# A ring of 18 weight pieces instead of 17, six pieces loaded among the branch granules, two by halves, and the opening gather done pair by pair

### Which function is being tuned?

```python
merged = (gates[..., 0, :] * (o_r @ w_br_ret) + gates[..., 1, :] * (o_f @ w_br_fox)
          + gates[..., 2, :] * (o_m @ w_br_mem))
x = x + merged @ w_out
return x + hier_moe(rmsnorm(x, g_norm2), ...)
...
for g in range(N_GROUPS):
    a = jnp.einsum('td,edf->tef', t, w_g[g])
    u = jnp.einsum('td,edf->tef', t, w_u[g])
    out = out + jnp.einsum('tef,efd->td', jax.nn.silu(a) * u * comb[:, g, :, None], w_d[g])
```

### What does the change do?

The ring gets an 18th buffer where the activations, `back` and the scratch rows lay; the activations of a pair go from two buffers to one, in dead constants. The buffers are renumbered, and the gates' slots with them, so that pieces 0 to 5 lie in memory that is free earlier: they are issued one behind each granule of the last three branch chunks, and the load of x for the residual follows them. Pieces 18 and 19 come in column halves, each half issued when `gu` of pair 0 has read it. The first gather is split in two of 128 columns, one for pair 0 ahead of `gu`, one for pair 1 behind it, and its `pick` is split likewise. In later pairs the copy of hT stands ahead of the copies of the gathered columns on DVE. Some semaphores are shared to make room for the new one.

```diff
-RAW_SLOTS, PART_SLOTS, PIECES = 4, 3, 17
+RAW_SLOTS, PART_SLOTS, PIECES = 4, 3, 18
...
+    plain("pick_half", 0, 0)
     s.append(("compact_low", 0, 1, 1, None))
-    plain("info", 1)
-    plain("pick", 0)
-    for j, bank in enumerate((5, 6, 2, 3)):
-        step("gather", 0, j, bank)
+    for j in range(2):
+        step("gather_half", 0, j, 5 + j)
+    plain("pick_half", 0, 1)
+    plain("weights", 0)
     for p in range(PAIRS):
         g, pl = divmod(p, 4)
         more = g + 1 < NG
         step("gu", p, 0, 2 + p % 2)
         if p == 0:
-            plain("weights", 0)
             plain("info", 2)
+            for j in range(2):
+                step("gather_half", 1, j, 5 + j)
             step("rows", 0, 0, 7)
...
-        if pl < 2 or more:
+        gathers = pl < 2 or more
+        if gathers:
             q = 2 * g + 1 + pl // 2
+            outs = []
             for j in range(2 * (pl % 2), 2 * (pl % 2) + 2):
+                outs.append(("gather_out", q, j, ring[0], None))
                 ring_step("gather", q, j)
+            plain("hT_out", p)
+            s.extend(outs)
         if p:
             plain("scatter", p - 1, 0)
-        plain("hT_out", p)
+        if not gathers:
+            plain("hT_out", p)
         if p:
             plain("scatter", p - 1, 1)
...
-        o_piece = [o_z + 8 * KB * i for i in range(12)] + [o_raw + (16 + 8 * i) * KB for i in range(3)] + [o_h + (8 + 8 * i) * KB for i in range(2)]
+        o_piece = [o_z + 8 * KB * i for i in (9, 10, 11, 4, 5, 3, 0, 1, 2, 6, 7, 8)] + [o_raw + (16 + 8 * i) * KB for i in range(3)] + [o_h + (8 + 8 * i) * KB for i in range(2)] + [o_ot]
...
-        act_g = at("act_g", [P, 2, DE], o_ot)
-        act_h = at("act_h", [P, 2, DE], o_ot + 2 * KB)
-        act_T = at("act_T", [P, 2, 256], o_ot + 4 * KB)
-        back = at("back", [P, 2, P], o_ot + 6 * KB, F32R)
-        back_a = at("back_a", [P, P], o_ot + 7 * KB)
-        back_b = at("back_b", [P, P], o_ot + 7 * KB + 512)
+        behind_const2 = (CONST["ownbatch"][0] + N_CONST2 + 7) // 8 * 8
+        assert behind_const2 + 3 * DE <= CONST["rev4"][0]
+        act_g, act_h, act_T = (at(name, [P, DE], o_const + 4 * (behind_const2 + DE * i)) for i, name in enumerate(("act_g", "act_h", "act_T")))
+        back = at("back", [P, 2, P], o_ot + 10 * KB, F32R)
+        back_a = at("back_a", [P, P], o_const + 4 * CONST["upper"][0])
+        back_b = logc
...
+            pe.wait_ge(piece_in[c % PIECES], 16 * (c // PIECES + 1 + (c >= PIECES and c % PIECES < 2)))
...
-        Z_OF = {C_RQK: 0, C_RV: 1, C_RG: 2, C_FQ: 3, C_FK: 4, C_FV: 5, C_MQ: 6}
-        GATE_SLOT = [3, 4, 6, 0, 1, 2]
+        Z_OF = {C_FQ: 0, C_FK: 1, C_RV: 2, C_RG: 3, C_RQK: 4, C_FV: 5, C_MQ: 6}
+        GATE_SLOT = [0, 1, 6, 4, 2, 3]
...
+        def xs_of(p, k):
+
+            if p < 2:
+                return (xs_odd if k // 4 else xs_even), 2 * p + k // 2 % 2 + 1
+            return (xs_odd if k // 2 % 2 else xs_even), 2 * (p // 2) + 2 + k // 4 + 1
...
+                    early = i - FIRST[C_BR + 3] + 1
+                    if early == 5:
+                        sp.wait_ge(br_add, 6)
+                    if 1 <= early < 6:
+                        load_piece(early)
+                    elif early == 6:
+                        load(x2[:, :, :], io["xtok"], s_x2)
...
-                    load(x2[:, :, :], io["xtok"], s_x2)
+                    sp.wait_ge(br_add, 3)
+                    load_piece(0)
                 elif kind == "residual" and i == 0:
                     sp.wait_ge(mt_ready, 8)
-                    for c in range(12):
+                    for c in range(6, 12):
...
+                if c in (PIECES, PIECES + 1):
+                    if c == PIECES:
+                        for half in range(2):
+                            sp.wait_ge(gu_half, half + 1)
+                            cols = slice(1024 * half, 1024 * half + 1024)
+                            for b in (c, c + 1):
+                                part, e = b % 6 // 2, 2 * (b // 6) + b % 2
+                                load(piece[b % PIECES][:, cols], io["wexp"][e, :, 2048 * part + 1024 * half:2048 * part + 1024 * half + 1024], piece_in[b % PIECES])
+                elif c < 6 * PAIRS - 4:
...
+                elif what == "gather_half" and j == 0:
+                    act.wait_ge(gather_done, 2 * a + j + 1)
+                    for k in range(4):
+                        ins = act.activation(xs[:, 0, k, P * a:P * a + P], ps[:, bank, P * k:P * k + P], ACT.Copy, scale=gk[:, 16 + k:17 + k])
+                        if k % 2:
+                            ins.then_inc(xs_even, 1)
                 elif what == "silu":
                     act.wait_ge(gu_ready, a + 1)
-                    if a >= 2:
-                        act.wait_ge(h_ready, a - 1)
-                    act.activation(act_g[:, a % 2, :], ps[:, 2 + a % 2, 0:DE], ACT.Silu).then_inc(silu_ready, 1)
+                    if a:
+                        act.wait_ge(h_ready, a)
+                    act.activation(act_g[:, :], ps[:, 2 + a % 2, 0:DE], ACT.Silu).then_inc(silu_ready, 1)
...
+                elif what == "pick_half":
+                    dve.wait_ge(info_out, 2)
+                    cols = slice(P * j, P * j + P)
+                    chain(dve.tensor_scalar(pick[:, cols], cst2("iota1")[:, cols], r_mine[:, 0:1], None, ALU.is_equal))
+                    dve.scalar_tensor_tensor(pick[:, cols], cst2("iota1")[:, cols], r_mine[:, 1:2], pick[:, cols].bitcast(F32), ALU.is_equal, ALU.add).then_inc(pick_ready, 1)
+                elif what == "gather_half" and j == 1:
+                    dve.wait_ge(gather_done, 2 * a + j + 1)
+                    for k in range(4, KT):
+                        ins = dve.tensor_scalar(xs[:, 0, k, P * a:P * a + P], ps[:, bank, P * (k - 4):P * (k - 4) + P], gk[:, 16 + k:17 + k], None, ALU.mult)
+                        if k % 2:
+                            ins.then_inc(xs_odd, 1)
...
-                elif what == "gather" and j % 2 == 1:
+                elif what == "gather_out" and j % 2 == 1:
...
-                        dve.wait_ge(dn_ready, a - 1)
-                    dve.tensor_copy(act_T[:, a % 2, :], ps[:, 4, 0:256]).then_inc(hT_evac, 1)
+                    if a:
+                        dve.wait_ge(dn_ready, a)
+                    dve.tensor_copy(act_T[:, :], ps[:, 4, 0:256]).then_inc(hT_evac, 1)
...
+                elif what == "gather_half":
+                    pe.wait_ge(pick_ready, a + 1)
+                    pe.wait_ge(xg_lo_ready, j + 1)
+                    for k2 in range(4):
+                        k = 4 * j + k2
+                        for x in (xg_hi, xg_lo):
+                            ins = mm(ps[:, b0, P * k2:P * k2 + P], x[:, k * P:(k + 1) * P], pick[:, P * a:P * a + P], start=x is xg_hi, stop=x is xg_lo, **kw)
+                    ins.then_inc(gather_done, 1)
...
+                        if a == 0 and k == 1:
+                            ins.then_inc(gu_half, 1)
...
+                    else:
+                        pe.wait_ge(*xs_of(1, 3))
+                        pe.wait_ge(*xs_of(1, 7))
```

More of the change, by code:

```diff
@@ L273, in moe_schedule @@
     plain("slots", 0)
+    plain("info", 1)
+    plain("pick_half", 0, 0)
     s.append(("compact_low", 0, 1, 1, None))
-    plain("info", 1)
-    plain("pick", 0)
-    for j, bank in enumerate((5, 6, 2, 3)):
-        step("gather", 0, j, bank)
+    for j in range(2):
+        step("gather_half", 0, j, 5 + j)
+    plain("pick_half", 0, 1)
+    plain("weights", 0)
     for p in range(PAIRS):
@@ L520, in program @@
         rstd_ready, act_hi, act_lo, acc_evac, post_done, sq_ready, hr_ready, ff_ready = (sem(n) for n in ("rstd_ready", "act_hi", "act_lo", "acc_evac", "post_done", "sq_ready", "hr_ready", "ff_ready"))
-        zneg_ready, ln_ready, logf_ready, turn_ready, even_turned, odd_turned, sums_ready, sums_evac = (sem(n) for n in ("zneg_ready", "ln_ready", "logf_ready", "turn_ready", "even_turned", "odd_turned", "sums_ready", "sums_evac"))
-        fqs_psum, fqs_ready, qdup_ready, kmask_ready, ret_s, ret_m, ret_q, ret_o = (sem(n) for n in ("fqs_psum", "fqs_ready", "qdup_ready", "kmask_ready", "ret_s", "ret_m", "ret_q", "ret_o"))
-        ret_sq, ret_rows, ret_t, ret_te, st_ready, st_done, qb_ready = (sem(n) for n in ("ret_sq", "ret_rows", "ret_t", "ret_te", "st_ready", "st_done", "qb_ready"))
+        zneg_ready, ln_ready, logf_ready, turn_ready, even_turned, odd_turned, sums_fqs_ready, sums_evac = (sem(n) for n in ("zneg_ready", "ln_ready", "logf_ready", "turn_ready", "even_turned", "odd_turned", "sums_fqs_ready", "sums_evac"))
+        fqs_ready, qdup_ready, kmask_ready, ret_s, ret_m, ret_q, ret_o = (sem(n) for n in ("fqs_ready", "qdup_ready", "kmask_ready", "ret_s", "ret_m", "ret_q", "ret_o"))
+        ret_sq, ret_rows, ret_t, ret_te, st_ready, st_done, qb_tables_ready = (sem(n) for n in ("ret_sq", "ret_rows", "ret_t", "ret_te", "st_ready", "st_done", "qb_tables_ready"))
```

(81 more changed lines are left out.)

### What did one profiled run look like?

How to read it: one execution, slowest core, us unless ns; L and a number is a source line. 1 busy time by engine, 2 the same in 40 slices (tenths; PEclk the granted TensorE clock), 3 DMA queues, 4 the chain that set the end, 5 groups by cost and what they waited for, 6 DMA issues and landing times.

```text
span 658.4 us, 9386 instructions
## 1 busy us (share of the span) xinstructions
PE 629.8 (96%) x3493; PEld 419.7 (64%) x3493; DVE 347.8 (53%) x739; ACT 255.1 (39%) x483; POOL 125.6 (19%) x139
## 2 busy tenths in 40 slices
PE   5999999998999999999999999999999999999995
PEld 3887888877888776778777878754433443343431
DVE  4649347995357565754456754565433434324312
ACT  5673343336324555565944234332221212221200
POOL 0017525664000410010000010012301311210311
PEclk9999999999999999999999999999999999999999
DMA  8975432364222833203967379999999999999993
GB/s 321 398 279 184 149 130 96 115 215 169 89 73 97 296 129 128 98 33 130 347 216 290 110 270 429 393 368 383 428 426 425 428 427 423 428 427 426 426 419 117
DMA packets 35808, 176.67 MB, mean 268 GB/s; under 512 B 4224, under 2 KB 4496, under 8 KB 23088
## 3 DMA queue, kind: packets, MB, share of 16 engines
q1 hardware_dynamic: 32784, 164.87, 63.5%
q0 software_dynamic: 2976, 11.16, 4.7%
HBM read 167.48 MB, written 9.06 MB: 268 GB/s over the span
## 4 chain that ended last, share of the span: by engine, by line
PE 73%; issue 9%; ACT 5%; SPq 4%; DMA 4%; DVE 4%; POOL 0%; POOLq 0%; ACTq 0%; DVEq 0%
PE banks L1649 13%; PE banks L1651 13%; PE banks L1650 13%; PE banks L2013 12%; PE banks L2038 7%; SPq L822 4%; DMA piece<-in_wexp 4%; PE banks L1997 2%; ACT z L1100 1%; PE banks L1852 1%; ACT w_hi L980 1%; PE banks L1931 1%; PE banks L1818 1%; DVE xs L1417 1%; DVE act_T L1445 1%
## 5 line engine op out<-in xcount | busy, mean ns | idle before, releaser
L1214 DVE TENSOR_TENSOR w_lo<-raw,w_hi 128x1024 fp32r<-128x1024 f32 (+1 forms) x81 | 128.3, 1595 | 74.4 <-ACT w_hi L980 74.1
L1649 PE MATMUL banks<-w_hi,hT_hi 128*128 128x512 f32 x312 | 124.6, 399 | 2.4 <-ACT z L1007 1.8
L1651 PE MATMUL banks<-w_hi,hT_lo 128*128 128x512 f32 x312 | 121.7, 390 | 0.0
L1650 PE MATMUL banks<-w_lo,hT_hi 128*128 128x512 f32 x312 | 121.6, 390 | 0.0
L980 ACT ACTIVATE w_hi<-raw 128x1024 fp32r<-128x1024 f32 x79 | 83.5, 1057 | 90.8 <-PE banks L1651 86.3
L2013 PE MATMUL banks<-piece,xs 128*64 128x512 f32 x512 | 114.7, 593 | 1.2 <-DMA piece<-in_wexp 0.7
L2013 PEld LDWEIGHTS banks<-piece,xs 128*64 128x64 f32 x512 | 38.4, 137 | 73.5 <-issue 70.0
L1649 PEld LDWEIGHTS banks<-w_hi,hT_hi 128*128 128x128 f32 x312 | 58.6, 188 | 15.7 <-issue 3.0
L1651 PEld LDWEIGHTS banks<-w_hi,hT_lo 128*128 128x128 f32 x312 | 58.6, 188 | 12.6
L1650 PEld LDWEIGHTS banks<-w_lo,hT_hi 128*128 128x128 f32 x312 | 58.7, 188 | 11.2
L2038 PE MATMUL banks<-piece,act_T 128*64 128x512 f32 x256 | 58.5, 598 | 1.3 <-DVE act_T L1445 0.2
(11 more groups left out here) (345 smaller groups left out, 945.1 us busy)
## 6 DMA issues: line engine op xcount, KB each, us to landing
piece<-in_wexp SPq DMA_DIRECT2D x92, 1024.0 KB, 19.0
raw<-in_wstream SPq DMA_DIRECT2D x79, 512.0 KB, 4.0
foxc<-in_foxc POOLq DMA_DIRECT2D x8, 512.0 KB, 4.7
memv<-in_memc SPq DMA_DIRECT2D x8, 512.0 KB, 4.8
memk<-in_memc SPq DMA_DIRECT2D x8, 512.0 KB, 5.0
piece<-in_wexp SPq DMA_DIRECT2D x8, 512.0 KB, 21.0
xT<-in_xT SPq DMA_DIRECT2D x1, 1536.0 KB, 10.9
xtok<-in_xtok SPq DMA_DIRECT2D x1, 1536.0 KB, 8.0
```

The costliest lines, as they stand in the source:

```text
L1214: dve.tensor_tensor(w_lo[:, i % PART_SLOTS, cols], raw[:, i % RAW_SLOTS, cols], w_hi[:, i % PART_SLOTS, cols].bitcast(F32), ALU.subtract). ...
L1649: mm(out, xh, wh, start=start, stop=False, skip_group_check=True)
L1650: mm(out, xh, wl, start=False, stop=False, skip_group_check=True)
L1651: return mm(out, xl, wh, start=False, stop=stop, skip_group_check=True)
```

### How fast was the old version?

| | |
|---|---|
| time, median of 3 runs | 661.24 us (660.25 to 663.04) |
| profiled execution, its own time | 660.32 us |
| span of that execution | 658.4 us |
| PE busy | 629.8 us (96%) |
| DVE busy | 347.8 us (53%) |
| ACT busy | 255.1 us (39%) |
| DMA over the span | 176.67 MB, mean 268 GB/s |
| pieces | 92 issues of 1024 KB, median 19.0 us to landing; 8 of 512 KB, 21.0 us |
| raw granules | 79 issues of 512 KB, median 4.0 us to landing |

### What was predicted before the run?

The prediction took the stream of expert pieces to bound the end, with TensorE close behind. One more piece, 2.46 us, plus an earlier down of pair 0, 1.5 us, gave about 4.0 us less: 657.2 us, range 654.5 to 660.2.

### Did it help?

New time over old: 0.9956, so close to no change.

The changed kernel took 658.34 us (657.41 to 659.59, 9 runs) against 661.24 us (660.25 to 663.04, 9 runs): ratio 0.9956, 95% interval 0.9943 to 0.9969. That is 2.9 us less, 2.0 to 3.8 us by the interval; 4.0 us less was forecast.

What follows compares the result with a forecast made beforehand.

Steps and rivals of the forecast that it cites:

- The likeliest outcome named: Whole kernel: faster by over 0.5%, chance 0.64; within 0.5% had 0.31, slower 0.05.
- the 18th buffer: Ring where the first down pieces come free: it holds one piece more, 2.46 us gained.
- What sets the end: From 444 us on: the stream of expert pieces at 427 GB/s sets the end, TensorE close behind.
- some tenths: Each pair on TensorE: some tenths of a us gained that hT waited behind copies.
- The mechanism named: First down of pair 0: the stream's place is fixed there; the queue had waited up to 5.8 us for it.
- The six early pieces: Ahead of the residual: 14.7 us of transfers moved, most coming to nothing as the ring fills earlier and stands full.
- The way to the other side: Branch stage: six pieces queue ahead of granules, TensorE runs dry; about 664.5 us if half of 14.7 us shows; slower 0.05.
- the split gather: Start of pair 0: about 2 us before 437.01 us, its down about 1.5 us earlier.
- one buffer for the activations: Pairs' activations: costs nothing, since a pair's down is long over when the next is turned.

### Why was the prediction right, and where a term was too large?

**The outcome.** 4.0 us less was forecast and 2.9 us were measured, 2.0 to 3.8 us by the interval. The likeliest outcome named, faster by over 0.5% (0.64), did not come by the median: the change made the kernel 0.44% faster (0.31 to 0.57%), which is the outcome that was given 0.31. The main cause of the gain is the 18th buffer: with everything else of the change and a ring of 17 the kernel took 660.77 us, as the kernel before.

**What sets the end: right.** The forecast was that the stream of expert pieces binds, at 427 GB/s, with TensorE close behind. With about 9.5 us of transfers left out in the middle of the stream the kernel took 656.07 us in place of 658.34 us, and TensorE's waits for pieces vanished. With the copy of hT (the turned activation) put back behind the copies of the gathered columns TensorE lost 1.25 us between 470 and 620 us, about 0.1 us in each pair where some tenths were forecast, its waits for pieces shrank from 2.9 to 0.2 us, and the time stayed (658.65 us), so there the two limits lie close together. One reading was wrong: the DMA of the kernel before did not run without a pause from 444 us on, since it fell to 301 GB/s from 452 to 456 us; without a break it ran at 420 GB/s and more from 456 to 630 us. The Trainium skill, in DMA: Bandwidth & Descriptors, section Where 436 GB/s comes from, puts the limit of a core's ports at 435 GB/s; the 426 GB/s of the windows agree. The same section has transfers from HBM bound by about 358 GB/s; the windows are above that, and the measurement decides.

**The 18th buffer: right, and the main cause.** The forecast gave it one piece, 1.05 MB at 427 GB/s, 2.46 us. With all of the change but a ring of 17 the kernel took 660.77 us, ratio 0.9999 (0.9985 to 1.0013) to the kernel before: the gain of 2.9 us is gone. With the 18th buffer alone in the kernel before it took 659.60 us, ratio 0.9973 (0.9961 to 0.9984), 1.8 us less. The mechanism named was that the stream cannot pass the point where the first pair frees its buffers, so that one buffer more puts one piece more ahead of it. The queue did wait up to 5.3 us for the first `down` (5.8 us before), and from 452 to 456 us the DMA fell to between 278 and 348 GB/s in every profiled execution. Whether an earlier `down` by itself moves the end is not shown: with the copy of hT put back it started 0.54 us later, and the time stayed within 0.3 us.

**The six early pieces: right that most of their 14.7 us comes to nothing.** They landed earlier, and the DMA then stood idle for 10.6 us between 404 and 420 us, since the next pieces are issued only behind the second residual (the other half of the sum that adds the projected branches to x) and the ones after those wait for the compaction of the rows and for pair 0. With the six put back at the residual the kernel took 659.40 us, ratio 0.9969 (0.9956 to 0.9983); 0.9 us lies between that and the change, within the intervals, and 1.5 us between the two profiled executions, so it stays open what they are worth.

**The way to the other side did not open.** The fear was that the six pieces hold up the granules of the branch stage, 512 KB loads on the same queue, and that TensorE runs dry there. These granules landed after 4.3 us in the median, 4.0 us before, and TensorE began the last part of the router's logits at 419.78 us, 419.85 us before.

**The term that was mis-sized: the split gather.** The forecast took pair 0 to start 2 us earlier and its `down` 1.5 us earlier, for splitting the gather of 256 columns into two of 128. Measured were 1.07 us (437.01 to 435.94 us) and 0.67 us (449.03 to 448.36 us). Of the 1.07 us, 0.45 us are a wait for the copy of the gathered columns that is gone. The chain of work that ended last, after (start, us, engine and line):

```profile
434.21 1.73 PE banks L2046 x16
435.94 3.58 PE banks L2070 x16
439.53 0.43 PE banks L2028 x3
439.96 1.84 PE banks L2046 x16
441.80 0.45 PE banks L2038 x4
442.25 3.58 PE banks L2070 x16
...
448.36 3.58 PE banks L2100 x16
```

The same chain before, at the second half of pair 0 and its `down`:

```profile
442.44 3.58 PE banks L2013 x16
...
449.03 3.58 PE banks L2038 x16
```

Matmuls of the gather before, from the timeline:

```profile
434.71 0.28 PE L1997 MATMUL banks<-pick_rows,xg_hi 128*128 128x256 f32 x1
434.83 0.28 PE L1997 MATMUL banks<-pick_rows,xg_lo 128*128 128x256 f32 x1
```

Halving the columns hardly shortened a matmul: those of 128 columns follow each other after 0.11 us, those of 256 columns after 0.12 us. So the 16 matmuls ahead of pair 0 took 1.73 us, and the 16 for pair 1, in front of the second half of pair 0, another 1.84 us, which they did not take there before; the second half started only 0.19 us earlier (442.44 to 442.25 us). The Trainium skill says in TensorE: Matmul & The Clock Gate, section Back-to-back issue gap, that the spacing of such pairs is set by the weight load as well as by the matmul, and its section LDWEIGHTS gives columns over 1.2, in ns; an estimate from that page for 128 columns is 107 ns, and the 0.11 us agree. The 81 ns that the first of these sections gives for 128 columns in a sustained stream are not what these rows show, and the measurement decides.

Even the 0.67 us are for the most part not the gather's. With the copy of hT put back and the gather split, the first `down` started at 448.90 us, 0.13 us earlier than before; the other 0.54 us are the order of hT, which the forecast had counted for TensorE alone. With the 1.5 us replaced by 0.67 us the sum is 2.46 + 0.67 = 3.1 us, against 2.9 us measured (2.0 to 3.8 us), but no run shows that the 0.67 us reached the end: the profiled executions differ by 2.4 us, which is the piece alone, and with a ring of 17, where pair 0 came earlier too, the time differed from the kernel before by 0.1 us, with 0.9 us of uncertainty. That one buffer for the activations costs nothing was not tried by itself.

### What carries over to other kernels?

Where a prefetched stream sets the end, find the release that it cannot pass. Loads moved ahead of it here mostly lengthened the idle time in front of it (10.6 us of their 14.7 us); what counted was the bytes that fit ahead of it, one buffer for one transfer time. Before an engine is given less work, or a stream is, look how far behind the next limit is: 9.5 us off the stream gave 2.3 us here, and 1.25 us on TensorE's way changed nothing that could be measured. Before a matmul is split by columns, look at how far apart the narrower ones start: here 128 columns in place of 256 saved 0.01 us of 0.12 us, and the split put 16 more matmuls further on into the same chain.

### What was not expected of the hardware?

In three of the seven profiled executions (the changed kernel with a ring of 17, the changed kernel with 9.5 us of transfers left out, and the kernel before with the 18th buffer alone) TensorE's granted clock falls between 421 and 423 us, at the end of the logits, to 0.50, its lower level of 1.2 GHz, and is back at 1.00 by 430 us. Two windows of the profiled execution with the 18th buffer alone, and the start of its pair 0:

```profile
420.00:424.00 4.00, 4.00 (x25) 3.66 (x25) 2.77 (x17) 2.29 (x5) 0.00 (x0) 0.72 1.04 401
424.00:428.00 4.00, 4.00 (x15) 1.79 (x14) 3.52 (x23) 0.60 (x1) 0.00 (x0) 0.50 1.08 411
```

```profile
439.18 3.65 PE L2012 MATMUL banks<-piece,xs 128*64 128x512 f32 x16 [0.45 <-ACT xs L1156]
```

What TensorE did before it fell was 24 matmuls of 36 columns, the logits, back to back; the same instructions ran at the full clock in the profiled execution of the kernel before. What brings the fall about is not shown. Pair 0 then starts at 439.18 in place of 437.01 us. Where the mean clock of an execution was 0.997 or more, the kernel before had spans of 658.4 to 659.4 us (nine runs, median 658.8) and the one with the 18th buffer alone 655.9 to 657.3 us (five runs, median 656.4), 2.4 us less, which is close to the 2.46 us of a piece; the changed kernel had 655.6 to 656.6 us by the same choice (five runs, median 656.0), which leaves little for anything but the buffer. This choice of runs was made after the fact. Six of the eleven runs with the 18th buffer alone had a lower mean clock, six of the fifteen of the kernel before; the six spans were 657.8 to 658.8 us (median 658.25), and those of the changed kernel's four runs of lower clock 656.5 to 657.8 us (median 656.95). So the rest of the change may pay where the clock falls, since it gives TensorE room; no experiment tried that.
